# Two-block language model step: the norm's factor put into the inputs, and projections evicted by ScalarE

### What is the reference?

```python
def rms_norm(x, g):
    return x * lax.rsqrt(jnp.mean(x * x, axis=-1, keepdims=True) + RMS_EPS) * g
...
h = rms_norm(x, pre_mix_norm)
# h @ w_in gives r, k, v, u, gate, z_r, z_c, each of 1024 columns
lerp_shift(p, mu) = p + (token_shift(p) - p) * mu           # for r, k and v
y = wkv7(r, decay, k, v, -kk, kk * a)                       # the recurrence, here in 8 chunks of 32
c = u * sigmoid(gate)
c = silu(layer_norm(conv31(c) + conv_b))                    # depthwise, 31 taps
# both branches are projected, gated with sigmoid(z_r) and sigmoid(z_c), summed and projected again
```

### Which lines change?

The first layer (r, k) runs on inputs of its own, `rk_hi` and `rk_lo`. Meanwhile VectorE makes `x_unit`, which is x times gain times `rstd`, and ScalarE and VectorE split it into `x_hi` and `x_lo` for the layers behind. Their blocks need no factor any more. ScalarE takes u, gate and z out of PSUM, gate and z through a sigmoid; the whole-slot sigmoids are gone. The values are mixed from PSUM: ScalarE writes the kept part, VectorE adds the shifted part two blocks later and frees the bank. The weights of the convolution's taps are made from block 2 on in steps of two, instead of from block 4 in steps of three. Core of the diff:

```diff
+            def value_keep(j):
+                act.wait_ge(sem("lora2_done"), 4)
+                act.wait_ge(sem("block_done"), L["v"].item0 + j + 1 + BANKS)
+                act.activation(slot(V)[:, j, :], pb[j % M_PER_UNIT][:, 0:T], ACT.Copy, scale=keep[...]).then_inc(sem("v_kept"), 1)
...
+            def z_evac(first, last):                      # now ScalarE's
+                for j in range(first, min(last, len(L["z"]) * M_PER_UNIT)):
+                    act.wait_ge(sem("block_done"), L["z"].item0 + j + 1 + BANKS)
...
+                    act.activation(o, z_bank(j), ACT.Sigmoid).then_inc(sem("evac_done"), 1)
...
@@ ScalarE, chunk loop @@
-                for j in range(BANKS + Z_FIRST[c], min(BANKS + Z_FIRST[c + 1], len(L["z"]) * M_PER_UNIT)):
-                    z_head(j)
-                if c == LN_SUM:
-                    act.wait_ge(sem("evac_done"), L["z"].evac0 + BANKS + KC)
-                    act.activation(slot(ZR), slot(ZR), ACT.Sigmoid).then_inc(sem("z_ready"), 1)
+                for j in range(Z_FIRST[c], Z_FIRST[c + 1] if c + 1 < NCHUNK else Z_FIRST[c] + 2):
+                    z_evac(j, j + 1)
+                    if BANKS + j < len(L["z"]) * M_PER_UNIT:
+                        z_head(BANKS + j)
                 if c == LN_VAR:
                     log_exp()
...
             act_head(act, L["conv_out"], 0, 0, 2)
-            act.wait_ge(sem("evac_done"), L["z"].evac1 + BANKS)
-            act.activation(slot(ZC), slot(ZC), ACT.Sigmoid).then_inc(sem("z_ready"), 1)
+            z_evac(Z_FIRST[NCHUNK - 1] + 2, Z_FIRST[NCHUNK])
...
@@ VectorE @@
+            def value_shift(j):
+                dve.wait_ge(sem("v_kept"), j + 1)
+                o = slot(V)[:, j, 1:T]
+                stt(o, pb[j % M_PER_UNIT][:, 0:T - 1], par_col("mu_rkv", 2 * KC + j), o, ALU.mult, ALU.add).then_inc(sem("evac_done"), 1)
...
             def v_hook(u, m):
-                prep(M_PER_UNIT * u + m)
+                i = M_PER_UNIT * u + m
+                if i >= 2:
+                    value_shift(i - 2)
+                prep(i)
+                if i == KC - 1:
+                    value_shift(KC - 2)
+                    value_shift(KC - 1)
...
-                for i in range(max(Z_CHUNK[c], Z_CHUNK[c - 1] if c else 0)):
-                    if i < Z_CHUNK[c]:
-                        z_evac(Z_FIRST[c] + i, Z_FIRST[c] + i + 1)
-                    if c and i < Z_CHUNK[c - 1]:
-                        z_rests(BANKS + Z_FIRST[c - 1] + i, BANKS + Z_FIRST[c - 1] + i + 1)
...
+                if c:
+                    z_rests(BANKS + Z_FIRST[c - 1], BANKS + Z_FIRST[c])
+                if c + 1 == NCHUNK:
+                    dve_rest(dve, L["conv_out"], 0, 0, 0)
+                    mix_rest(0, range(KC // 2), GATE, y_hi, y_lo)
```

More of the change, by code:

```diff
@@ L140, in build @@
         mix_tmp, rate_tmp = slot(BK), slot(BK + 1)
-        unmixed = [slot(BK), slot(BK + 1), sub[:, 0:8, :]]
+        unmixed = [slot(BK), slot(BK + 1)]
         y_hi = nc.alloc_sbuf_tensor_at("y_hi", [P, KC, T], F32R, offset=arena_base + 8 * BK * T * 4)
         y_lo = nc.alloc_sbuf_tensor_at("y_lo", [P, KC, T], F32R, offset=arena_base + 8 * (BK + 1) * T * 4)
+        rk_hi = nc.alloc_sbuf_tensor_at("rk_hi", [P, KC, T], F32R, offset=arena_base + 8 * A * T * 4)
+        rk_lo = nc.alloc_sbuf_tensor_at("rk_lo", [P, KC, T], F32R, offset=arena_base + 8 * TMP * T * 4)
+        x_unit = slot(W)
         PE_TILES, NDIAG, DIAG_LEAD = 2 * PE_PAIRS, 56, 22
@@ L147, in build @@
         diag = [t[:, HEAD * i:HEAD * i + HEAD] for t in diag_tiles for i in range(4)]
-        DIAG_BLOCK, DIAG_STEPS = 4, 3
+        DIAG_BLOCK, DIAG_STEPS = 2, 2
         Z_EARLY, Z_CHUNK = 2, (2, 2, 2, 2, 1, 1, 1, 3)
@@ L743, in _ @@
             pool.wait_ge(sem("sub_dma"), 16)
-            pool.wait_ge(sem("mixed"), 3 * KC)
             link(pool.memset(mt, 0.0))
@@ L837, in high @@
                 act.wait_ge(sem("x_ready"), KC * n + k + 1)
-                act.activation(x_hi[:, k, :], x_res[:, k, :], ACT.Copy, scale=par_col(name, o + k)).then_inc(sem("x_hi_ready"), 1)
+                o_hi = x_hi if n else rk_hi
+                act.activation(o_hi[:, k, :], x_res[:, k, :], ACT.Copy, scale=par_col(name, o + k)).then_inc(sem("x_hi_ready"), 1)
             def square_of(k):
@@ L868, in mix_keep, with unit_highs @@
                 for k in tiles:
-                    first = L["rk"].evac0 + KC * i if i < 2 else L["v"].evac0
-                    act.wait_ge(sem("evac_done"), first + k + 1 + BANKS)
-                    act.activation(slot((R, K, V)[i])[:, k, :], unmixed[i][:, k, :], ACT.Copy,
+                    act.wait_ge(sem("evac_done"), L["rk"].evac0 + KC * i + k + 1 + BANKS)
+                    act.activation(slot((R, K)[i])[:, k, :], unmixed[i][:, k, :], ACT.Copy,
                                    scale=keep[:, KC * i + k:KC * i + k + 1]).then_inc(sem("mix_kept"), 1)
+            def unit_highs(tiles):
+                for k in tiles:
+                    act.wait_ge(sem("unit_ready"), k + 1)
+                    act.activation(x_hi[:, k, :], x_unit[:, k, :], ACT.Copy).then_inc(sem("unit_hi_ready"), 1)
+            def value_keep(j):
+                act.wait_ge(sem("lora2_done"), 4)
+                act.wait_ge(sem("block_done"), L["v"].item0 + j + 1 + BANKS)
+                act.activation(slot(V)[:, j, :], pb[j % M_PER_UNIT][:, 0:T], ACT.Copy, scale=keep[:, 2 * KC + j:2 * KC + j + 1]).then_inc(sem("v_kept"), 1)
             def rk_mixes(u, m):
+                if u == 1:
+                    unit_highs((2 * m, 2 * m + 1))
                 if (u, m) == (2, 0):
@@ L919, in v_stages @@
                 i = M_PER_UNIT * u + m
+                if i == 2:
+                    value_keep(0)
+                if i >= 2:
+                    value_keep(i - 1)
                 if i == 0:
@@ L959, in tap_weights, with ug_evac @@
                                        scale=par_col("conv_dw_pe", 2 * (CONV_TAPS * q + CONV_TAPS - 1 - s) + c)).then_inc(sem("tap_ready"), 1)
[L961 to L964, removed]
+            def ug_evac(j):
+                act.wait_ge(sem("block_done"), L["ug"].item0 + j + 1 + BANKS)
+                if j == 0:
+                    act.wait_ge(sem("evac_done"), L["ug"].evac0 + BANKS)
+                o = slot(U)[:, j, :] if j < KC else slot(GATE)[:, j - KC, :]
+                act.activation(o, pb[j % M_PER_UNIT][:, 0:T], ACT.Copy if j < KC else ACT.Sigmoid).then_inc(sem("evac_done"), 1)
+            def z_evac(first, last):
+                for j in range(first, min(last, len(L["z"]) * M_PER_UNIT)):
+                    act.wait_ge(sem("block_done"), L["z"].item0 + j + 1 + BANKS)
+                    if j == Z_EARLY:
+                        act.wait_ge(sem("tap_summed"), CONV_TAPS * PE_PAIRS)
+                    o = slot(ZR)[:, j, :] if j < KC else slot(ZC)[:, j - KC, :]
+                    act.activation(o, z_bank(j), ACT.Sigmoid).then_inc(sem("evac_done"), 1)
             def ug_stages(u, m):
                 i = M_PER_UNIT * u + m
-                if u == 0:
-                    mix_keep(2, (2 * m, 2 * m + 1))
+                if i == 0:
+                    value_keep(KC - 1)
+                else:
+                    ug_evac(i - 1)
                 if i == DIAG_BLOCK:
                     act.wait_ge(sem("dve_stages"), PAIRS_MADE)
-                if i == 9:
+                if DIAG_STEPS * (i - DIAG_BLOCK) == 16:
                     act.wait_ge(sem("dve_stages"), R_DECAYED)
@@ L976, in ug_stages @@
                     tap_weights(0, step, min(step + DIAG_STEPS, NDIAG // 2))
-                if i == M_PER_UNIT * len(L["ug"]) - 3:
-                    gate_half(0)
             act_layer(act, L["rk"], rk_mixes, begin=lambda: norm_root(0), nxt=L["lora_in"])
@@ L986, in _ @@
             z_head(LOOKAHEAD)
-            gate_half(1)
+            ug_evac(2 * KC - 1)
             def v_rows(c):
@@ L1021, in _ @@
             v_rows(0)
-            for j in range(BANKS, BANKS + Z_EARLY):
-                z_head(j)
-            tap_weights(0, NDIAG // 2, CONV_TAPS)
+            for j in range(Z_EARLY):
+                z_evac(j, j + 1)
+                z_head(BANKS + j)
+            tap_weights(0, DIAG_STEPS * (M_PER_UNIT * len(L["ug"]) - DIAG_BLOCK), CONV_TAPS)
             for q in range(1, PE_PAIRS):
@@ L1439, in low @@
                 dve.wait_ge(sem("x_hi_ready"), X_BASE[n] + k + 1)
-                stt(x_lo[:, k, :], x_res[:, k, :], par_col(name, o + k), x_hi[:, k, :].bitcast(F32),
+                hi, lo = (x_hi, x_lo) if n else (rk_hi, rk_lo)
+                stt(lo[:, k, :], x_res[:, k, :], par_col(name, o + k), hi[:, k, :].bitcast(F32),
                     ALU.mult, ALU.subtract).then_inc(sem("x_lo_ready"), 1)
@@ L1488, in mix_shift @@
                 for k in tiles:
-                    dve.wait_ge(sem("mix_kept"), KC * (i if i < 2 else 4) + k + 1)
-                    o = slot((R, K, V)[i])[:, k, 1:T]
```

(50 more changed lines are left out.)

### What does the profiler show before the change?

One profiled execution on the slowest core, in us unless ns is written; L12 is line 12 of the kernel. 1 busy time (PEld: TensorE's weight loads), 2 busy tenths in 40 slices (PEclk: granted clock), 3 DMA queues, 4 the chain that ended last, 5 costly groups with the idle time before them and its releaser, 6 DMA issues.

```text
span 1371.8 us, 30059 instructions
## 1 busy us (share of the span) xinstructions
PE 1321.5 (96%) x12384; PEld 1260.9 (92%) x12384; DVE 995.9 (73%) x1636; ACT 774.1 (56%) x1353; POOL 115.4 (8%) x151
## 2 busy tenths in 40 slices
PE   7999999999999999999997999999999998999998
PEld 7998979899989999989995899999999788999986
DVE  5769999969876664585898867886565755887754
ACT  5596775558555443464669655444455465644443
POOL 3000000000002110000203002221000100122100
PEclk9999999989999999999999999999999999999999
DMA  7734521223645537545672355556563621555461
GB/s 238 213 116 155 184 64 34 95 64 102 205 125 185 184 123 235 193 135 179 198 217 73 113 173 174 183 163 199 176 196 137 217 93 62 185 185 183 172 210 63
DMA packets 197810, 212.70 MB, mean 155 GB/s; under 512 B 8972, under 2 KB 186924, under 8 KB 197564
## 3 DMA queue, kind: packets, MB, share of 16 engines
q1 hardware_dynamic: 195132, 201.46, 46.0%
q0 software_dynamic: 2464, 9.52, 2.2%
q10 hardware_dynamic: 96, 0.02, 0.0%
HBM read 209.33 MB, written 1.65 MB: 154 GB/s over the span
## 4 chain that ended last, share of the span: by engine, by line
PE 87%; DVE 6%; ACT 3%; DMA 1%; issue 1%; SPq 0%; DVEq 0%; ACTq 0%
PE pb L473 21%; PE pb L475 21%; PE pb L474 21%; PE pb L2424 2%; PE pb L2748 1%; PE pb L2749 1%; PE pb L2750 1%; DVE w_lo L517 1%; DVE pj L1686 1%; PE pb L2249 1%; PE pb L2260 1%; PE pb L2368 1%; ACT pj L1295 1%; DMA raw<-in_ffn_w_down_dram 1%; PE pb L2369 1%
## 5 line engine op out<-in xcount | busy, mean ns | idle before, releaser
L517 DVE TENSOR_TENSOR w_lo<-raw,w_hi 128x1024 fp32r<-128x1024 f32 (+2 forms) x384 | 468.8, 1224 | 140.0 <-ACT w_hi L511 139.1
L511 ACT ACTIVATE w_hi<-raw 128x1024 fp32r<-128x1024 f32 (+2 forms) x384 | 396.3, 1041 | 293.5 <-PE pb L475 213.1
L473 PE MATMUL pb<-x_hi,w_hi 128*128 128x256 f32 x1848 | 525.8, 284 | 2.7 <-DVE w_lo L517 2.4
L474 PE MATMUL pb<-x_lo,w_hi 128*128 128x256 f32 x1848 | 523.0, 283 | 0.0
L475 PE MATMUL pb<-x_hi,w_lo 128*128 128x256 f32 x1848 | 523.0, 283 | 0.0
L473 PEld LDWEIGHTS pb<-x_hi,w_hi 128*128 128x128 f32 x1848 | 354.9, 192 | 5.4 <-DVE w_lo L517 3.4
L474 PEld LDWEIGHTS pb<-x_lo,w_hi 128*128 128x128 f32 x1848 | 354.9, 192 | 0.2
L475 PEld LDWEIGHTS pb<-x_hi,w_lo 128*128 128x128 f32 x1848 | 354.8, 192 | 0.0
L766 POOL TENSOR_TENSOR sub<-sub,rstd 128x256 f32<-128x256 f32 x66 | 71.9, 1104 | 581.2 <-ACT sub L1159 581.2
L473 PE MATMUL pb<-act_hi,w_hi 128*128 128x256 f32 x392 | 111.1, 284 | 3.4 <-DVE w_lo L517 3.4
L475 PE MATMUL pb<-act_hi,w_lo 128*128 128x256 f32 x392 | 110.9, 283 | 0.0
(11 more groups left out here) (369 smaller groups left out, 2273.7 us busy)
## 6 DMA issues: line engine op xcount, KB each, us to landing
raw<-in_ffn_w_up_dram SPq DMA_DIRECT2D x55, 1024.0 KB, 5.2
raw<-in_w_in_dram SPq DMA_DIRECT2D x28, 1024.0 KB, 5.1
raw<-in_ssd_w_in_dram SPq DMA_DIRECT2D x20, 1024.0 KB, 5.3
raw<-in_ffn_w_down_dram SPq DMA_DIRECT2D x16, 1024.0 KB, 5.6
raw<-in_fox_w_in_dram SPq DMA_DIRECT2D x16, 1024.0 KB, 5.9
raw<-in_ffn_w_down_dram SPq DMA_DIRECT2D x16, 896.0 KB, 5.5
raw<-in_ffn_w_gate_dram SPq DMA_DIRECT2D x11, 1024.0 KB, 5.3
raw<-in_ssd_w_out_dram SPq DMA_DIRECT2D x8, 1024.0 KB, 5.2
```

Source lines behind the costliest of these rows:

```text
L473: pe.matmul(o, w_hi[m][:, k, :], hi[:, k0 + k, :], start=first and k == 0, stop=False)
L474: pe.matmul(o, w_hi[m][:, k, :], lo[:, k0 + k, :], start=False, stop=False)
L511: act.activation(piece(ly, u, w_hi[m], nk, m), raw_piece(ly, u, s, nk, m), ACT.Copy).then_inc(sem("w_hi_ready"), 1)
L517: dve.tensor_tensor(piece(ly, u, w_lo[m], nk, m), raw_piece(ly, u, s, nk, m), piece(ly, u, w_hi[m], nk, m).bitcast(F32), ALU.subtract).the ...
```

### How fast was the old version?

| what | value |
| --- | --- |
| median of three runs | 1372.23 us (1372.19 to 1375.6) |
| the profiled execution's own time, its span | 1373.59 us, 1371.8 us |
| TensorE, weight load busy | 96%, 92% |
| VectorE, ScalarE busy | 73%, 56% |
| the chain that ended last | PE 87%, DVE 6%, ACT 3% |
| VectorE busy from 105 to 245 us | 33.15, 33.20, 33.67 and 32.03 of each 35 us |
| ScalarE busy from 70 to 105 us | 33.63 of 35 us |
| chain from 230.17 to 269.7 us | on VectorE throughout, but for three gaps of 0.3 to 0.5 us |

### What was predicted before the run?

TensorE was taken to bound nearly everything, except VectorE from about 230 to 269 us in the chunk loop. The terms -2.0 + 6.4 + 0.9 + 1.0 gave +6.3, hence 1378.5 us, range 1372.5 to 1382.5.

### Faster or slower?

New time over old: 1.0098, so slower.

The changed kernel is slower: 1388.96 us (median of 6 runs, 1384.77 to 1392.14), beside 1373.55 us for six runs of the kernel before. The ratio is 1.0098, 95% interval [1.0077, 1.0119], so about 13.5 us more; the two medians lie 15.4 us apart. The profiled execution took 1387.99 us, its span is 1386.0 us against 1371.8 us, which is 14.2 us more.

The account below looks back on a forecast made before the run.

Parts of the forecast that it names:

- -2.0 + 6.4 + 0.9 + 1.0 = +6.3: Whole kernel: less VectorE work, late SiLUs, layer-norm square and turn from values to u add up to 6.3 us more.
- VectorE's relief: VectorE-bound middle of the chunk loop: of the evacuations leaving VectorE (0.42 us each), five of z save about 2.0 us.
- the late SiLUs: Last chunk: ScalarE's SiLUs and u copies wait behind two z evictions, so TensorE's last output product comes about 6.4 us later.
- the square of the layer norm: One chunk before the last: ScalarE's square waits behind a z block and a table load, delaying TensorE's sums 0.9 us.
- the turn from the value blocks to the u blocks: Projections: a value's bank comes free two blocks later, about when TensorE needs it; an estimated 1 us more.
- The rival that VectorE's relief would shorten the chunks: Chunk loop: some 1.5 us saved over four chunks, late SiLUs absorbed by sums, about 1369 us; faster 0.13, same 0.15.

### Why was the prediction right about the direction and too small in size?

**The main cause** was foreseen in its first half. ScalarE now evicts two z blocks before the convolution's SiLUs. It works through a fixed list, so SiLUs that began at 305 us before wait for a z block that ends at 312 and for the weight split and the table load behind it, and begin at 314.7. The copies of the chunk's solved rows out of PSUM (the u copies) stand behind the SiLUs, and TensorE's last output product needs them: TensorE waited 6.4 us, and the product began at 322.16 instead of 314.42 us, 7.74 later. Forecast were 6.4 us for this place, and the steps were right: from the start of that eviction to the end of the copies the forecast had 10.1 us, measured are 9.9. The proof is the kernel with only the last three z blocks put back on VectorE and one sigmoid over them afterwards: 1.0018 of the time before, with the interval [0.9995, 1.0041], instead of 1.0098. So about 11 of 13.5 us hang on where these three evictions stand; as work for ScalarE they are 1.1 us.

The wait of 6.4 us made the product only 4.98 us later than TensorE was already. Behind the layer-norm sums it was 2.76 us late, at the wait 1.3: the kernel before had run the stretch from 303 to 306 us at a granted clock of 0.50, the changed one ran at 1.00 from 302 to 315.7 us. These 1.5 us were not in the forecast.

**The step that failed: the sum, -2.0 + 6.4 + 0.9 + 1.0 = +6.3, left out two terms behind the last output product, together 5.05 us.** Its own terms were VectorE's relief, the late SiLUs, the square of the layer norm, and the turn from the value blocks to the u blocks.

- The third of those evictions. By its program TensorE starts the group-norm sums only when all z blocks have left PSUM. ScalarE takes the last one behind a weight split (1.05 us) and a table load (1.28 us, from the SiLUs' table to the sigmoid's). Before, the sums began 0.54 us after the end of the product ahead of them; now 3.1 us. That is 2.6 us more. The forecast named the two evictions before the SiLUs and put this one at nothing without a reason.
- The clock. TensorE, idle for 6.4 us, was granted half of its clock until about 330.5 us: the last output product took 1.93 instead of 1.08 us, the sums 5.33 instead of 3.69 us, 2.5 us more. With filler matmuls in the waits they took 1.14 and 3.72 us at full clock. The Trainium skill, "TensorE: Matmul & The Clock Gate", section "What's actually happening", says that the array's clock is halved when it has been idle; the granted clock of 0.50 here agrees.

**The step that was wrong: VectorE's relief in the chunk loop, "five of z, so about 2.0 us goes".** VectorE did bound three chunks of the kernel before, at 12.88 to 13.35 us each; the chain there has six gaps of 0.30 to 0.49 us, where the table of the kernel before counts three. But TensorE's own path through a chunk was just behind: the chunk ahead of them, bound by TensorE, took 12.82 us before and 12.84 after. Going by that, about half a microsecond per chunk could be won and about 1 us in all. From the u copies of chunk 0 to those of chunk 4 it was 52.3 us before and 52.5 after: one chunk took 14.1 us, with a gap of 0.97 us on TensorE for which the profile shows no releaser. In the kernel with the last three z blocks put back one chunk took 15.25 us, part of it at a granted clock of 0.50.

**The small terms.** The square of the layer norm behind a z block: forecast 0.9 us, measured 1.05 (from 1.71 to 2.76 us late). The turn from values to u: forecast 1.0 us, measured 1.9 (from 0.45 to 2.31 us late), since two banks came late and not one: TensorE waited 1.1 and 0.9 us, and both waits were gone with the mix one block earlier. TensorE was there 2.4 us sooner then, but the whole kernel was not faster (1.0108 against 1.0098), so this term was not shown to reach the end.

**What holds.** The terms at their places add up to 12.8 us at the second group-norm sums: 0.45 at the start, 1.86 at the turn, -0.74 up to chunk 0, 0.14 in the loop, 1.05 for the square, 4.98 for the SiLUs, 3.41 for the last eviction with the slow product, 1.64 for the slow sums. Up to the start of the last output product that is 7.74 us, and the forecast's sum of 6.3 came near it by errors that partly cancel: 2.1 us too little in the loop, 0.9 at the turn and 0.15 for the square, 1.4 too much for the SiLUs, 0.3 too much at places that it left out. The remaining 1.4 us of the span lie behind 392 us, in code that the change does not touch; runs of one kernel scatter by more (1384.8 to 1392.1 us), and their cause is open. The rival that VectorE's relief would shorten the chunks and the late SiLUs be absorbed did not happen: the 12.79 us at the second group-norm sums are still 12.78 at the sums of the next norm, so nothing in between took them up.

### What carries over to other kernels?

Before an eviction moves to another engine, read that engine's list at the place where it will stand: what comes behind it now waits for the block, and a function with another table costs a load there (1.28 us here). Taking work from the engine that bounds a stretch wins only down to the second slowest, so compare both periods first. For a long wait that TensorE gets, ask what a half clock behind it would cost (2.5 us here behind waits of 6.4 and 3.1 us), and look for the last place where a bank must be free, not only for the bulk of the evictions.

### What did the runs show of the hardware?

- After a wait of 6.4 us TensorE ran at the half clock for some 8 us (322.2 to about 330.5), and 3.1 us of these were a second wait. Smaller gaps stood at half-clock stretches too: in the kernel with the last z blocks put back, a gap of 0.83 us at 237.4 us came just before 3 us at 0.50. A gap is not needed: in the kernel before, the stretch from 303 to 306 us had 0.50 while TensorE was busy from 298 to 314 us by the profile.
- A table load took 1.28 us and the sigmoid behind it began 0.01 us later (325.46 and 326.75). The Trainium skill, "ScalarE: Activation LUTs", section "What ACT_TABLE_LOAD costs", gives 1283 ns for the load, which agrees, and adds a drain of about 1380 ns for each switch; no such drain is seen here, where the weight split ahead ended at 325.44 and the load began at 325.46.
- Gaps on TensorE for which the profile shows no releaser differ between kernels that differ elsewhere: the one amid the lower products was 1.52 us before, 0.91 after, 2.23 with the earlier mix, 2.27 with the last z blocks put back, 1.87 with both and 0.91 with the filler.
